# An encoder layer on eight cores: more buffers in the first transform, and work moved between two blocks

**Profiler page.** The page is one execution under the profiler, slowest core; times in us unless marked ns, Lnnn a source line. Parts: engine busy times, 40 slices in busy tenths (PEclk is TensorE's granted clock), DMA queues, the critical chain, the costliest instruction groups (busy, mean ns, idle before and its releaser), DMA issues.

```text
span 2962.3 us, 50401 instructions; the slowest of 8 cores (2939.1 to 2962.3 us)
## 1 busy us (share of the span) xinstructions
PE 2701.7 (91%) x16357; PEld 1340.7 (45%) x16357; DVE 1363.8 (46%) x1902; ACT 1078.7 (36%) x2108; POOL 604.4 (20%) x712
## 2 busy tenths in 40 slices
PE   5753878999999999999999999999889999999998
PEld 4521334544544544444554444444344444444453
DVE  3433345546456346246555634634524625446242
ACT  3322234444444334234444433424313414134231
POOL 2632221212212112012331211201111201112000
PEclk9965889999999999999999999999989999999999
DMA  7887798665664664655674567474565465464643
GB/s 183 225 192 174 164 197 249 208 213 160 208 216 160 186 225 155 202 193 172 206 241 160 164 196 257 152 282 172 143 153 199 152 204 165 152 223 143 205 151 120
DMA packets 194281, 557.25 MB, mean 188 GB/s; under 512 B 39109, under 2 KB 61501, under 8 KB 193475
## 3 DMA queue, kind: packets, MB, share of 16 engines
q1 hardware_dynamic: 172063, 481.73, 50.5%
q0 software_dynamic: 18800, 60.58, 9.5%
q10 hardware_dynamic: 3168, 11.72, 1.0%
HBM read 486.73 MB, written 105.11 MB: 200 GB/s over the span
## 4 chain that ended last, share of the span: by engine, by line
PE 73%; DMA 8%; DVE 4%; issue 2%; ACT 1%; SPq 0%; DVEq 0%; POOL 0%; ACTq 0%; POOLq 0%
PE ps L1559 20%; PE ps L1546 17%; PE ps L1495 9%; PE ps L589 5%; PE ps L1529 3%; PE ps L1506 3%; PE ps L1511 3%; PE ps L596 2%; PE ps L1217 2%; DMA sb<-y_s 1%; PE ps L1480 1%; PE ps L1188 1%; PE ps L578 1%; PE ps L1520 1%; DMA sb<-w_up 1%
## 5 line engine op out<-in xcount | busy, mean ns | idle before, releaser
L1559 PE MATMUL ps<-sb,sb 128*128 128x512 bf16 x3072 | 746.8, 386 | 10.0 <-DMA sb<-wdn_bf 9.8
L1546 PE MATMUL ps<-sb,sb 128*128 128x512 bf16 x2688 | 608.2, 380 | 0.0
L1559 PEld LDWEIGHTS ps<-sb,sb 128*128 128x128 bf16 x3072 | 291.9, 99 | 334.3 <-issue 33.1
L1546 PEld LDWEIGHTS ps<-sb,sb 128*128 128x128 bf16 x2688 | 261.0, 98 | 315.3 <-issue 6.9
L1747 DVE TENSOR_TENSOR sb<-sb 128x512 bf16<-128x512 f32 x384 | 265.4, 715 | 288.8 <-ACT sb L1687 286.0
L1687 ACT ACTIVATE sb<-ps 128x512 f32<-128x512 f32 x384 | 225.4, 598 | 391.2 <-PE ps L1546 354.9
L1495 PE MATMUL ps<-sb,sb 128*128 128x512 bf16 x1536 | 351.3, 382 | 8.3 <-PEq L1283 8.1
L1275 POOL TENSOR_TENSOR sb<-sb,sb 128x512 bf16<-128x512 bf16 x184 | 210.9, 1165 | 628.2 <-ACT sb L1226 628.1
L1764 POOL TENSOR_TENSOR mT<-sb,sb 128x512 bf16<-128x512 f32 x96 | 121.2, 1263 | 772.2 <-DVE sb L1730 772.2
L1730 DVE TENSOR_TENSOR sb<-ps,sb 128x512 f32<-128x512 f32 x192 | 131.5, 691 | 319.6 <-PE ps L1506 301.4
L1721 DVE TENSOR_TENSOR sb<-ps,sb 128x512 f32<-128x512 f32 x192 | 130.9, 688 | 299.8 <-PE ps L1559 247.1
(11 more groups left out here) (133 smaller groups left out, 2776.4 us busy)
## 6 DMA issues: line engine op xcount, KB each, us to landing
sb<-wdn_bf SPq DMA_DIRECT2D x192, 512.0 KB, 3.8
sb<-wup_bf SPq DMA_DIRECT2D x176, 512.0 KB, 4.0
sb<-wg_bf SPq DMA_DIRECT2D x88, 512.0 KB, 5.7
sb<-xsr SPq DMA_DIRECT2D x81, 512.0 KB, 5.7
sb<-xp SPq DMA_DIRECT2D x64, 512.0 KB, 6.3
sb<-waf_bf SPq DMA_DIRECT2D x48, 512.0 KB, 7.1
sb<-wout_bf SPq DMA_DIRECT2D x44, 512.0 KB, 4.4
yp<-sb SPq DMA_DIRECT2D x32, 512.0 KB, 4.0
```

Source lines behind the costliest of these rows:

```text
L1546: ins = e.matmul(b.tile[:, :], lhsT=chunk("up", st, f // 2, kt * 256 + (f % 2) * 128, 128), rhs=xnT[:, :, kt, :], start=(kt == 0), stop=(k ...
L1559: ins = e.matmul(b.tile[:, :], lhsT=actT[:, i * 4 + f, t * 128:(t + 1) * 128], rhs=chunk("dn", st, hf * 8 + i, f * 512, 512), start=(i == ...
```

**Timings so far.**

| | before |
|---|---|
| time, median of 3 runs | 2957.67 us (2956.16 to 2965.69) |
| the profiled execution's own time | 2963.85 us |
| its span, slowest core | 2962.3 us (cores: 2939.1 to 2962.3) |
| TensorE busy | 2701.7 us, 91% |
| VectorE, ScalarE, GpSimd busy | 1363.8, 1078.7, 604.4 us |
| bytes read from and written to HBM | 486.73 MB, 105.11 MB |
| mean granted TensorE clock | 0.955 to 0.961 by core |

**Task.**

```python
def trunk(x, ...):
    h = concatenate([meta, x], axis=1)
    z = rms_norm(h, norm_mix_g) @ w_in                 # 1024 -> 512 q + 128 k + 128 v + 512 u + 2048 gates
    q, k, v, u, g = split(z)
    a = window_attention(rope(q), rope(k), v, sink) @ w_attn_out    # band of 128 each way, 16 meta keys, sink
    f = fourier_mix(u) @ w_fourier                     # Re FFT2 over the rows and over each 128 channels
    gates = sigmoid(g + b_gate)
    h = h + (gates[..., :1024] * a + gates[..., 1024:] * f) @ w_out
    t = rms_norm(h, norm_mlp_g) @ w_up                 # 1024 -> 4096
    h = h + square(relu(t)) @ w_down
    return rms_norm(h, norm_final_g)[:, 16:]
```

**Change tried.**

- F0 has six buffers for the u chunks, six for the results of A and four for y_p on its way back, in space of actT that the first block doesn't use; F1 keeps its four, three and two and continues on the same semaphores.
- The fold of the Fourier weights (two sums on GpSimd for each of four pieces) has its sums after two different tiles. Three more casts of late weights stand among the tiles, fewer within F0.
- The first supertile's attention loads are issued after tile step P 9, not P 14, and its xnT load after P 11. The stores and the load of the first seven chunks stand behind steps 26 to 44 of F0, not 0 to 20.
- The second supertile's attention loads are issued ahead of its predecessor's first twelve chunk loads.
- The up chunks are read as float32 in the second supertile too, and stored as bf16 there and not in the first.
- The steps of FS are spread over other points.

```diff
@@ -290,8 +290,8 @@
 
     wut = nc.alloc_sbuf_tensor_at("wut", [128, 4, D], F32, offset=xh_off)
     csf = nc.alloc_sbuf_tensor_at("csf", [128, 128], F32, offset=fT_off)
-    wfab = [nc.alloc_sbuf_tensor_at("wfab%d" % i, [128, D], F32, offset=xnT_off + 4096 * i) for i in range(2)]
-    wfo = nc.alloc_sbuf_tensor_at("wfo", [128, D], BF16, offset=q_off)
+    wfab = [nc.alloc_sbuf_tensor_at("wfab%d" % i, [128, D], F32, offset=act_off + 4096 * i) for i in range(2)]
+    wfo = nc.alloc_sbuf_tensor_at("wfo", [128, D], BF16, offset=act_off + 8192)
 
     KC_P, KC_S = 7, 5
     FW = OWN + NA_S + 8
@@ -310,6 +310,10 @@
         return tb, ab, yb, fr, fs, uc, ya
 
     SP1 = fourier_space(TR, "p1", [128, KA_P, 2, 2, NBO_P], KC_P, 2, 4)
+    SP0 = (SP1[0], SP1[1], [nc.alloc_sbuf_tensor_at("yb_p0%d" % k, [128, KC_P, 512], BF16, offset=act_off + 1024 * KC_P * k)
+                            for k in range(4)], SP1[3], SP1[4],
+           [nc.alloc_sbuf_tensor_at("uc_p0%d" % k, [128, 4, 512], BF16, offset=act_off + 4096 * k) for k in range(6)],
+           [nc.alloc_sbuf_tensor_at("ya_p0%d" % k, [128, 4, 512], BF16, offset=SP1[1] + 4096 * k) for k in range(6)])
     TB_s = WR.alloc([128, KA_S, 2, 2, 2, NBO_S], BF16)
     TR2 = Arena(nc, TR.base, TR.end)
     TR2.n = 100
@@ -428,12 +432,17 @@
 
     class Fourier:
 
-        def __init__(self, tag, sq, na, nb, nbo, kc, fa, space, tb, S_tb, parts, u_src, y_scr):
+        def __init__(self, tag, sq, na, nb, nbo, kc, fa, space, tb, S_tb, parts, u_src, y_scr, like=None):
             self.tag, self.sq, self.na, self.nb, self.nbo, self.fa, self.tb = tag, sq, na, nb, nbo, fa, tb
             self.yb, self.frame, self.fsp, self.ucs, self.yas = space[2], space[3], space[4], space[5], space[6]
             self.parts, self.u_src, self.y_scr, self.S_tb = parts, u_src, y_scr, S_tb
-            self.S_uc, self.S_yb, self.S_ya = [slots(tag + n, len(l)) for n, l in (
-                ("uc_in", self.ucs), ("yb_in", self.yb), ("ya_out", self.yas))]
+            if like is None:
+                self.S_uc, self.S_yb, self.S_ya = [slots(tag + n, len(l)) for n, l in (
+                    ("uc_in", self.ucs), ("yb_in", self.yb), ("ya_out", self.yas[0:3]))]
+                self.uc0, self.yb0, self.ya0 = 0, 0, 0
+            else:
+                self.S_uc, self.S_yb, self.S_ya, self.uc0, self.yb0, self.ya0 = like.S_uc, like.S_yb, like.S_ya, 2, 4, 2
+            self.once = len(self.yas) > 3
             self.ka = na // 2 + 1
             self.long = sq == 2
 
...
@@ -488,9 +498,9 @@
     spread(tile_slots(*segs[2])[:1], 256, 257)
     spread(tile_slots(*segs[2])[1:], 261, 352)
     spread([("F1", FS, segs[2][1])], 353, 354)
-    spread(FS.of("A"), 362, 414)
-    spread(FS.of("B"), 448, 484)
-    spread(FS.of("C"), 486, 500)
+    spread(FS.of("A"), 358, 414)
+    spread(FS.of("B"), 418, 484)
+    spread(FS.of("C"), 486, 504)
 
     def stat(i, c):
         j = (i % 8) * 3 + c
...
@@ -527,9 +541,10 @@
         b, u = PS.at(F.key(m))
         if kind == "A":
             k = j // 4
-            if k >= 3:
-                stored(e, F.S_ya, k - 3)
-            dst, src = F.yas[k % 3][0:2 * F.ka, j % 4, :], b.tile[0:2 * F.ka, :]
+            n_ = len(F.yas)
+            if not F.once and k >= n_:
+                ya_stored(e, F, k - n_)
+            dst, src = F.yas[k % n_][0:2 * F.ka, j % 4, :], b.tile[0:2 * F.ka, :]
         elif kind == "B":
             k0, n, rows = F.cuts[j], F.cuts[j + 1] - F.cuts[j], 128 if g < 4 else 4
             tile_, row, at = (F.frame, 4 * FW, g * FW) if g < 4 else (F.fsp, FW, 0)
@@ -555,7 +570,8 @@
 
         evacuated(e, F, F.number[("A", 4 * c + 3, 0)])
         e.dma_start(out=F.y_scr[:, 4 * c:4 * c + 4, :].rearrange("m b c -> m (b c)"),
-                    in_=F.yas[c % 3][0:2 * F.ka, :, :].rearrange("m b c -> m (b c)")).then_inc(F.S_ya[c % 3].sem, 16)
+                    in_=F.yas[c % len(F.yas)][0:2 * F.ka, :, :].rearrange("m b c -> m (b c)")
+                    ).then_inc(F.S_ya[c % 3].sem, 16)
 
     def folded_u(e, kt, copy):
 
...
@@ -1031,14 +1047,16 @@
         kind, st, k = chunks[n]
         return {"g": wg_bf, "af": waf_bf, "out": wout_bf, "up": wup_bf, "dn": wdn_bf}[kind], k
 
-    direct = [n for n in range(48) if chunks[n][0] in ("g", "out", "up")]
-    kept = {n: sum(1 for o in direct[:i] if o % RING == n % RING) for i, n in enumerate(direct)}
-
-    loaded = {n: sum(1 for o in range(n % RING, n, RING) if o not in kept) for n in range(len(chunks)) if n not in kept}
+    direct = [n for n in range(96) if chunks[n][0] == "up" or (n < 48 and chunks[n][0] in ("g", "out"))]
+    keep_now = [n for n in direct if n >= 48 or chunks[n][0] != "up"]
+    turn = lambda ns, n: sum(1 for o in ns if o < n and o % RING == n % RING)
+    dirno, kept = {n: turn(direct, n) for n in direct}, {n: turn(keep_now, n) for n in keep_now}
+    loaded = {n: sum(1 for o in range(n % RING, n, RING) if o not in dirno) for n in range(len(chunks)) if n not in dirno}
+    kept_of = {(chunks[n][0], chunks[n][2]): n for n in keep_now}
 
     def chunk_landed(e, n):
 
-        s_, m = (S_dir[n % RING], kept[n]) if n in kept else (S_ring[n % RING], loaded[n])
+        s_, m = (S_dir[n % RING], dirno[n]) if n in dirno else (S_ring[n % RING], loaded[n])
         e.wait_ge(s_.sem, s_.after(m))
 
     def chunk_kept(e, n):
@@ -1068,16 +1086,17 @@
 
         kind, st, k = chunks[n]
         dst, k = chunk_src(n)
-        if n in kept:
-            chunk_landed(e, n)
-            e.dma_start(out=dst[k, :, :], in_=ring[n % RING][:, :]).then_inc(S_keep[n % RING].sem, 16)
+        if n in dirno:
+            if n in kept:
+                chunk_landed(e, n)
+                e.dma_start(out=dst[k, :, :], in_=ring[n % RING][:, :]).then_inc(S_keep[n % RING].sem, 16)
             return
         if st == 0 and kind == "af":
             e.wait_ge(S_cast[0].sem, 16 * 4)
             e.wait_ge(S_wfs.sem, S_wfs.after(3))
         elif st == 0:
             e.wait_ge(S_cast[1 + k // 4].sem, 16 * 4)
-        elif st == 1 and n - 48 in kept:
+        elif (kind, k) in kept_of and kept_of[(kind, k)] == n - 48:
             chunk_kept(e, n - 48)
         slot_free(e, n)
         e.dma_start(out=ring[n % RING][:, :], in_=dst[k, :, :]).then_inc(S_ring[n % RING].sem, 16)
@@ -1090,11 +1109,11 @@
         e.dma_start(out=ring[n % RING][:, :].rearrange("p (a b) -> p a b", b=1024),
                     in_=src[k].rearrange("p (a b) -> p a b", b=1024)).then_inc(S_dir[n % RING].sem, 16)
 
-    def pool_directs(e, kind, k):
-
-        for n in direct:
-            if n >= RING and chunks[n - RING][0] == kind and chunks[n - RING][2] == k:
-                pool_direct(e, n)
+    def pool_directs(e, kind, st, k):
+
+        n = chunk_no[(kind, st, k)] + RING
+        if n in dirno:
+            pool_direct(e, n)
 
     NS = 12
 
@@ -1321,25 +1340,25 @@
             e.dma_start(out=sinke[64:128, :], in_=sinkd[0:1, 0:4].partition_broadcast(64)).then_inc(S_sink.sem, 16)
             for (kind, x, m) in tile_slots(*segs[0])[1:]:
                 sp_slot(e, kind, x, m)
-                if (kind, x) == ("P", 14):
-                    e.wait_ge(S_wfs.sem, S_wfs.after(3))
+                if (kind, x) == ("P", 9):
                     stores_done(e, 7)
                     e.dma_start(out=qT[:, :, :], in_=qT_scr[0:4, :, :].rearrange("t p c -> p t c")).then_inc(S_ql.sem, 16)
                     e.dma_start(out=kT[:, 0:640], in_=kT_scr[0, :, 0:640]).then_inc(S_ql.sem, 16)
                     e.dma_start(out=Vp[:, 0:5, :], in_=V_scr[0, 0:5, :, :].rearrange("k p c -> p k c")
                                 ).then_inc(S_ql.sem, 16)
+                if (kind, x) == ("P", 11):
+                    e.dma_start(out=xnT[:].rearrange("p t a b -> p t (a b)"),
+                                in_=xnT_scr[0:4, :, :].rearrange("t p c -> p t c")).then_inc(S_xnl.sem, 16)
             stores_done(e, segs[0][1])
+            e.wait_ge(S_wfs.sem, S_wfs.after(3))
             for j in range(len(F0.ucs)):
                 sp_uc(e, F0, j)
             nxt = 0
             for m in range(len(F0.steps)):
                 sp_fourier(e, F0, m)
-                if m in (0, 4, 8, 12, 16, 18, 20):
+                if m in range(26, 47, 3):
                     load_chunk(e, nxt)
                     nxt += 1
-                if m == F0.last("A"):
-                    e.dma_start(out=xnT[:].rearrange("p t a b -> p t (a b)"),
-                                in_=xnT_scr[0:4, :, :].rearrange("t p c -> p t c")).then_inc(S_xnl.sem, 16)
             assert nxt == RING
             for t in range(4):
                 e.dma_start(out=xh[:, t, :], in_=x_src(0, t)).then_inc(S_xh[t].sem, 16)
@@ -1392,12 +1411,15 @@
                 for (t_, src) in zip(wfab, (w_fa, w_fb)):
                     e.dma_start(out=t_[:, :], in_=src[k, :, :]).then_inc(S_wfl.sem, 16)
 
-            def folded(k):
-                e.wait_ge(S_wfl.sem, S_wfl.after(2 * k + 1))
-                if k:
```

(55 more changed lines are left out.)

**Estimate beforehand.** TensorE was taken to bound the second block's stages, but to wait mostly for transfers where the change acts. Terms -20 - 17 - 9 + 10 - 6 = -42 us off 2957.7 gave 2916 us, range 2890 to 2944.

**After the run.** The kernel now needs 1.0% less time.

The changed kernel takes 2931.33 us (median of 5 runs, 2924.83 to 2938.84), the kernel before 2962.04 us over all five of its runs: a ratio of 0.9898, with a 95% interval of 0.9875 to 0.9921, so about 30 us less. The profiled executions, 2963.85 and 2924.99 us, lie 39 us apart, 8 more than the medians; the traces show that pair. All times and ratios here leave out the executions in which the cores of one die ran at a visibly lower granted clock, and each ratio is taken against executions of the kernel before from the same session.

A forecast was written before the change was run, and what follows sets the result against it.

The forecast's parts named there:

- the first block: Up to the second block: shorter waits for pass A's buffers, V_scr and y_p, some given back to transfers; -20 us.
- the attention loads: First supertile of the second block: V_scr loads queued late on SyncE, now issued earlier; -17 us for the 18.9 us wait.
- the down chunk's wait: First supertile: taking out sixteen up stores (8 MB) should remove most of the 9.8 us wait for wdn_bf; -9 us.
- one loss in the second supertile: Up chunks read as float32 and stored there: about the same wait and some up-projection stalls appear; +10 us.
- the late transform: B steps begin a supertile earlier, spread over 66 points, not 36; one round trip may be exposed; net -6 us.
- only moved: First block: chunk stores and casts are only moved, so transfers give back some of roughly 51 us.
- losing case: Second supertile's float32 chunks and stores stall TensorE 30 us; denser front gives back the rest and 20 more; 2968 us; slower 0.05.

**Why the prediction was right, and where its steps were not.**

The time was forecast as 42 us less, 2916 us in a range of 2890 to 2944, for three gains (the first block, the attention loads, the down chunk's wait), one loss in the second supertile and a little from the late transform. Measured were 2931 us and about 30 us less. The direction and the range held. Two terms were mis-sized, one wait was foreseen in the wrong shape, and two of the errors offset each other: on the median core of the traced pair the second block began 11 us earlier, not 20, while the stretch from there to the third supertile's attention shrank by 25 us, where the terms for it gave 16. That these errors have opposite signs is luck.

**The main cause.** The change pays because it moves transfers together with the waits: in the first block, and in the up-projections that read float32 chunks, transfers are what TensorE waits for. The largest part is in the first two supertiles, where the stretch from the first gate matmul to the third supertile's attention fell from 351.3 to 326.4 us once the stores of the up chunks had left the first supertile and the attention loads were issued earlier. With the loads alone it was 343.3 us and the kernel gained nothing (1.0002); both parts without the rest of the change gave 10 us (0.9966). In the first block the second block's start came 17 us earlier (means of three kernels with either first block, 296.4 and 279.8 us; 11 us in the changed kernel's own trace). There the transform fell from 89.1 to 61.5 us. With the new buffers alone it still took 85.9 us and the time stayed (0.9995); with all of the change but the added casts among the tiles it took 81.5 us. So in the transform it is the three casts of float32 weights that count, 20 us, but most of that came back among the tiles, which ended at 187.3 us with the casts there and at 171.9 us without. Whether the casts would pay without the buffers was not run. The rest of the kernel took 2304.0 us before and 2300.0 after; over all kernels run, 2302.2 to 2305.1 with the old spread of the late transform and 2297.6 to 2300.1 with the new one.

**The first block, -20 us.** I took 16.3 us for a wait for the buffers of step A's results, 7.7 us for attention loads issued earlier, 8 us for the results read back (y_p), and gave some back. It came to -17 us on average (-11 in the changed kernel's own trace). The reason was in part wrong: a store that holds a buffer looked like a shortage of buffers and was a shortage of transfers. With buffers alone pass A ran 14 us faster, and TensorE then waited 16.8 to 20.6 us at a time for y_p. The casts, which I had called "only moved", were worth more to the transform than the buffers. The attention and xnT loads moved among the tiles were worth 9 us to the transform (70.7 us with them put back where they were, 61.5 in the changed kernel), but the second block's start hardly moved (282.1 and 283.5 us). The first chunks' stores were never moved alone. The start of the second block also waits longer than before, 11.8 to 13.5 us against 8.0, about 4 us that the sum didn't have.

**What I left without a price: the tiles.** The prediction named three more casts among the tiles only in its losing case. All eight cores of the changed kernel have one wait of 11.6 to 23.5 us there, where before none was over 6.5. The trace shows the way: the xnT store of one tile is long in landing, ScalarE may not overwrite its buffer, and TensorE stops.

```profile
ACT sb L803 <- DMA xnT_scr<-sb: 18.8, 1, 18.8
```

That is ScalarE's longest wait on core 0 between 100 and 160 us. Between 90 and 130 us the DMA share of that core was 0.94, before 0.82:

```profile
90.00:130.00 40.00, 32.66 (x331) 24.20 (x337) 20.22 (x35) 16.83 (x44) 24.95 (x34) 0.81 0.94 215
```

The share alone doesn't explain the wait: with the casts put back core 0 had 0.98 there, and the long wait was gone. Either the casts or the loads put back take it away (8.5 and 6.9 us at most). The transform behind then takes 20 or 9 us longer, and the second block begins 3 us later or 1 us earlier.

**The attention loads of the second supertile, -17 us for an 18.9 us wait.** This is the term that was most mis-sized. Alone it gave 8 us in its stretch and nothing measurable in the time, since the wait for the first down chunk grew to 12.7 to 15.9 us. The core of the kernel before that had no such wait, and yet took 348.9 us against 349.8 to 353.7, was in the trace I had.

**The up stores, -9 us and +10 us.** Taking 8 MB of stores out of the first supertile removed the wait for the first down chunk altogether, and with it the stretch to the third supertile's attention fell by 17 us (343.5 with the stores back, 326.4 without). In the stretch this term was worth nearly twice its price; in the time of the whole kernel, waits of the second supertile included, 11 us by the two ratios (0.9935 and 0.9898, whose intervals just overlap). The loss came in the second supertile, as forecast, but not at up or down chunks: it is the wait for the attention loads, 17.0 us on core 0, which had come to the first supertile in the same way. It needs float32 up chunks in flight and an issue behind the twelve chunk loads; without the first (chunks stored in the first supertile) and without the second (third loads issued earlier) it was gone on every core. It struck three of eight cores of the changed kernel with 16.2 to 21.9 us. In the three other kernels that have both conditions it was over 8 us on 19 of 24 cores, so the changed kernel's trace shows fewer such waits than its relatives do.

**Which cores it strikes** is in the traces too: those on which GpSimd issued its first float32 up chunk before SyncE issued the V load. On core 0 of the changed kernel the chunk is ahead by 0.3 us:

```profile
595.05 1.58 POOL L1109 DMA_DIRECT2D sb<-w_up  x3 [11.97 <-PE ps L1554]
595.33 0.46 SPq L1612 DMA_DIRECT2D sb<-V_scr  x1
```

On core 2 the V load is ahead by 0.5 us:

```profile
598.22 0.46 SPq L1612 DMA_DIRECT2D sb<-V_scr  x1
598.68 1.58 POOL L1109 DMA_DIRECT2D sb<-w_up  x3 [11.97 <-PE ps L1554]
```

The first took 27.0 us to land, the second 8.5. No run forces this order, so it is read from the traces and not tested.

**The late transform, -6 us.** The waits for y_s fell from 15.4 to 12.4 us (medians of the eight cores, 1500 to 2400 us), with the one exposed round trip that was foreseen: the longest wait rose from 2.5 to 4.2 us to 5.3 to 6.5. The rest of the kernel is 4 us shorter. The term held in sign and roughly in size; the new spread was never run alone.

**The losing case** had up-projection stalls of 30 us in the second supertile. They did not come: with the third supertile's loads issued earlier too, no core waited for up or down chunks there, and all cores took 322 to 330 us for the stretch, against 321 to 327 on the undisturbed cores of the changed kernel. Its 2968 us also doesn't follow from its terms: all gains given back and 20 us more make 2978 us.

What stays open: whether the third loads moved up are a gain (their median was 8 us lower, their ratio the same), what the first block's edits would give without those of the second, and what ends the longer wait at the second block's start.

**What to carry to other kernels.**

Where a wait for a buffer whose store is slow stands beside busy transfers, price it as transfers first: here the DMA share was 0.87 to 1.05 between 190 and 210 us on the eight cores, and more buffers alone moved a 16.3 us wait one stage down. Compare the cores of one trace before pricing a wait: a core that lacks the wait and ends its stretch with the others (348.9 us against 349.8 to 353.7) says that the wait costs little, one that ends it earlier (321 to 327 us against 337 to 346) that it costs nearly its length. Issue a load of many small rows before the large transfers that it would share the engines with, and don't leave that order to a race of two engines; the traces suggest it, no run tried it. Move transfers out of the stage where most engines wait for them, and price the stage they go to as well; parts that are worth little alone (1.0002, 0.9995 and 0.9966 here) can be worth 1% together.

**What the runs showed of the hardware.**

The load of V for the next supertile (240 or 288 KB, rows of 384 bytes) took 4.8 to 27.0 us from issue to landing on core 0 of the changed kernel after 280 us, median 6.9; on core 5 before, 5.7 to 28.6. The long one is each time that beside the float32 up chunks (288 KB). The q load of 512 KB issued just ahead of it landed within 7.9 us on every core of the changed kernel; before, it did so within 8.1 us on three cores, and took 22 to 25 us on the five others, where it too ran beside the float32 chunks. This is the DMA traffic of core 0 of the changed kernel in the 20 us of that wait, 603 to 623 us (total, then by queue: packets, MB, share of 16 engines):

```profile
DMA packets 1703, 4.00 MB, mean 200 GB/s; under 512 B 793, under 2 KB 793, under 8 KB 1702
## 3 DMA queue, kind: packets, MB, share of 16 engines
q0 software_dynamic: 703, 2.54, 76.0%
q1 hardware_dynamic: 999, 1.44, 23.4%
```

The 793 small packets are about the 768 rows of the load (6 blocks of 128). In the middle of the wait, 604 to 616 us, the plain queue had little but these rows, and the two queues moved the same number of packets:

```profile
q0 software_dynamic: 468, 1.70, 87.7%
q1 hardware_dynamic: 466, 0.18, 9.8%
```

A row of 384 bytes took 0.04 us of an engine and a packet of the converting queue 0.36 us (share times 12 us times 16 engines, over the packets), so each row paid for one packet of the other queue: 48 rows per engine at 0.40 us are 19 us, and that is an estimate from these lines. The Trainium skill, page "DMA: Bandwidth & Descriptors", section "SWDGE vs HWDGE vs iDMA", says that the software and the hardware queues feed different internal queues of a DMA engine, which takes turns between them. The equal counts agree with that; how much one turn takes isn't shown.

Whether the load falls into this goes with the order of issue, by a fraction of a microsecond. These are the eight cores of the changed kernel (the first float32 up chunk's issue against that of the V load, and the converting queue's packets until V landed):

| core | first float32 chunk issued | V load to landing | converting packets | TensorE's wait |
|---|---|---|---|---|
| 6 | 1.05 us before | 31.1 us | 864 | 21.9 us |
| 0 | 0.28 us before | 27.0 us | 863 | 17.0 us |
| 4 | 0.28 us before | 26.1 us | 860 | 16.2 us |
| 7 | 0.07 us after | 11.5 us | 320 | 1.3 us |
| 5 | 0.12 us after | 14.3 us | 290 | 4.0 us |
| 3 | 0.35 us after | 9.9 us | 213 | none |
| 1 | 0.36 us after | 9.5 us | 93 | none |
| 2 | 0.46 us after | 8.5 us | 68 | none |

In the 48 core traces of the six kernels whose V load stands beside float32 up chunks, it took 6.5 to 21.9 us in the 15 where it was issued first, and 22.6 to 33.7 us in the 33 where a float32 chunk was.

An up chunk costs more engine time when it is converted on the way. In the lines of 603 to 623 us the converting queue moved 2.54 MB in 76.0% of 20 us, 167 GB/s; the plain loads of the kernel before, on core 5 in the same stretch, moved 5.49 MB in 72.2%, 380 GB/s:

```profile
q1 hardware_dynamic: 1505, 5.49, 72.2%
```

Both counts are of bf16 bytes. An up chunk of 512 KB in bf16 thus cost about 3.1 us of all 16 engines when it came as float32 and 1.4 us when it came as bf16 (0.52 MB by either rate). Most of the difference is that the float32 chunk is twice as long to read: the sixteen chunks that the changed kernel reads so once more raise the bytes read from 486.73 to 495.11 MB, by 0.52 MB each. By bytes read the rates are 335 and 380 GB/s. This fits the weight of the casts in the first transform and of the up chunks in their first supertile; the casts' own rate was not read.
